# Seven conditioning groups moved between a sum of squares and its root, and whole-block low parts throughout the u sections

### What is the reference?

```python
for l in range(DEPTH):                                  # 2 layers
    mod = silu(c) @ ada_w[l] + ada_b[l]                 # conditioning: (1024 -> 6*1024) per sequence
    sh1, sc1, g1, sh2, sc2, g2 = split(mod, 6)
    h = rmsnorm(x, norm_mix_g[l]) * (1 + sc1) + sh1
    x = x + g1 * mixer_l(h)                             # layer 0: ab_w_in, ab_w_out; layer 1: hg_w_in, hg_w_out
    h = rmsnorm(x, norm_ffn_g[l]) * (1 + sc2) + sh2
    x = x + g2 * peer(h, peer_wq[l], peer_keys[l], peer_u[l], peer_v[l])
y = rmsnorm(x, final_norm_g)
```

### Which lines change?

Groups 0, 1, 2 are computed between the sum of squares of norm 1 and its root's return (bank 6, 7, 5), groups 4 and 5 in the same place of norm 2, groups 10 and 11 in that of norm 3. Their weights are loaded whole, 2048 KB a group, into free parts of the big buffer: three at the end of the retention mixer, two in the last quarter of `v0`, two at the end of HGRN2. Their rows are copied by ACT after the first block of the following stage, turned by PE between its third and fourth block (`turn_gap`), and their columns written by ACT at blocks 4 to 6. The five groups left (3, 6, 7, 8, 9) stay in the octets of `u0`, now the first five of nine; `ab_out` and `wq0` have none, and blocks 48 to 71 of `u0` (and 40 to 47 but for two turns) run without conditioning. The low part of every u block is now one instruction.

```diff
-OCTETS = (LATE - 2) // 2
+GAPS = ((0, 1, 2), (4, 5), (10, 11))
+IN_U = (3, 6, 7, 8, 9)
+GAP_READ = (3, 5, 7)
...
+            def load_gap(b):
+
+                for n, g in enumerate(GAPS[b]):
+                    pool.dma_start(gap_w[b][:, n], t["ada_w"][1][4 * g:4 * g + 4].rearrange("s p d -> p s d")).then_inc(gap_landed[n], 16)
...
+                pool.wait_ge(gap_full, GAP_READ[2 * l])
                 if l == 0:
-                    for g in (1, 2):
-                        next_half(g, 0)
-                        next_half(g, 1)
+                    pool.wait_ge(gap_turned, 1)
...
             pool.wait_ge(ada_read, 2 * 12)
-            next_half(0, 0)
-            next_half(0, 1)
+            pool.wait_ge(mixer_done, 1)
+            pool.wait_ge(state_stored, 64)
+            load_gap(0)
             peer(0)
+            pool.wait_ge(w_made, 105)
+            load_gap(1)
...
             pool.dma_start(t["hg_p"], h_out).then_inc(state_stored, 16)
+            load_gap(2)
             peer(1)
...
+            def gap_out(b, block):
+
+                done = GAP_READ[b] - len(GAPS[b])
+                if block == 1:
+                    for n in range(len(GAPS[b])):
+                        act.wait_ge(gap_full, done + n + 1)
+                        act.activation(gap_rows[n], ps[:, GAP_BANK[n], :], ACT.Copy).then_inc(gap_row, 1)
+                elif 4 <= block < 4 + len(GAPS[b]):
+                    g = GAPS[b][block - 4]
+                    act.wait_ge(gap_turned, b + 1)
+                    for q in range(4):
+                        c, lo = 4 * g + q, NS * (4 * (block - 4) + q)
+                        ins = act.activation(mod[:, c, :], ps[:, 7, lo:lo + NS], ACT.Identity, bias=ada_b[:, 1, c:c + 1])
+                    ins.then_inc(gap_read, 1)
...
-            def split_low(name, i, s, whole=False):
+            def split_low(name, i, s):
 
                 if (nxt := after(name, i, s)) is not None:
-                    (low_whole if whole else low)(nxt[0], nxt[2], (s + 1) % 4)
+                    (low_whole if nxt[2][0] == "u" else low)(nxt[0], nxt[2], (s + 1) % 4)
...
-            def linear(name, src, entry, together=False):
+            def linear(name, src, entry, gap=None):
 
                 step = linear_step(name, src, entry=entry)
-                if together:
+                if gap is not None:
                     first_two(name, entry)
-                    for s in (2, 3):
-                        linear_step(name, src)(0, s)
+                    linear_step(name, src)(0, 2)
+                    turn_gap(gap)
+                    linear_step(name, src)(0, 3)
...
+            def condition_gap(b):
+
+                if b == 0:
+                    pe.wait_ge(glue_free, made.at(-2))
+                for n in range(len(GAPS[b])):
+                    pe.wait_ge(gap_landed[n], 16 * (b + 1))
+                    for k in range(KC):
+                        lo = GROUP * (k % 4)
+                        ins = pe.matmul(ps[lo:lo + GROUP, GAP_BANK[n], :], cs[:, NS * k:NS * k + GROUP],
+                                        gap_w[b][:, n, k // 2, ROWS * (k % 2):ROWS * (k % 2) + ROWS], start=k < 4, stop=k >= 4, skip_group_check=True)
+                    ins.then_inc(gap_full, 1)
+
+            def turn_gap(b):
+
+                pe.wait_ge(gap_row, GAP_READ[b])
+                for n in range(len(GAPS[b])):
+                    for q in range(4):
+                        lo = NS * (4 * n + q)
+                        ins = pe.matmul(ps[:, 7, lo:lo + NS], gap_rows[n][:, P * q:P * q + P], pick_rows[:], start=True, stop=True,
+                                        skip_group_check=True)
+                ins.then_inc(gap_turned, 1)
...
             def peer(l):
                 sum_squares(squares, 2 * l + 1)
-                if l == 0:
-                    first_two("wq0", 3)
-                    octet(linear_step("wq0", hs), 0, 1, begun=2)
-                    octet(linear_step("wq0", hs), 1, 2)
-                else:
-                    linear("wq1", hs, 6, together=True)
+                condition_gap(2 * l)
+                linear(f"wq{l}", hs, 3 * l + 3, gap=2 * l)
...
-                    octet(step, 0, 3)
-                    with pe.Fori(1, OCTETS) as o:
-                        octet(step, o, o + 3)
+                    octet(step, 0, 0)
+                    with pe.Fori(1, len(IN_U)) as o:
+                        octet(step, o, o)
+                    for s in range(RING):
+                        step(2 * len(IN_U), s)
+                        if s < 2:
+                            turn(len(IN_U) - 1, s)
+                    section(pe, "u0", step, groups=(2 * len(IN_U) + 1, LATE - 2))
...
             peer(0)
             sum_squares(squares, 2)
-            linear("hg_in", hs, 4, together=True)
+            condition_gap(1)
+            linear("hg_in", hs, 4, gap=1)
```

More of the change, by code:

```diff
@@ L278, in trunk @@
         squares = Region(r2.at).take(KC, T)
+        gap_w = [Region(N_KEYS * T_PROMPT - U_SLOTS * D_MODEL if b != 1 else 72 * T_PROMPT).take(len(GAPS[b]), RING, D_MODEL) for b in range(3)]
+        gap_rows = [oh[:, n % 2, ROWS * (n // 2):ROWS * (n // 2) + ROWS] for n in range(3)]
+        GAP_BANK = (6, 7, 5)
         gates = big[:, 0:N_KEYS * T_PROMPT].rearrange("p (e t) -> p e t", t=T_PROMPT)
@@ L675, in peer @@
                 act.wait_ge(state_stored, 64 if l == 0 else 80)
-                if l == 0:
-                    for octet in range(2):
-                        copy_out("wq0", query, ACT.Copy, (2 * octet, 2 * octet + 1), between=lambda n: next_layer(octet, n % 8))
-                        copy_out("wq0", query, ACT.Copy, (2 * octet + 1, 2 * octet + 2))
-                else:
-                    copy_out("wq1", query, ACT.Copy, (0, WQ // 4))
+                for i in range(2):
+                    copy_out(f"wq{l}", query, ACT.Copy, (i, i + 1), between=lambda n: gap_out(2 * l, n))
+                copy_out(f"wq{l}", query, ACT.Copy, (2, WQ // 4))
                 name, before = f"u{l}", EXP // RING * l
@@ L705, in peer, with octet @@
                     act.sem_inc(gate_free, 2)
[L707 removed]
+                    def octet(o, k, g):
                         for n in range(8):
[L709 removed]
+                            if k is not None:
+                                next_layer(k, g, n)
                             expert_in(o * 2 + n // 4, n % 4)
[L711 to L713 removed]
+                    octet(0, None, None)
+                    octet(1, 0, IN_U[0])
+                    with act.Fori(2, len(IN_U)) as o:
+                        octet(o, o - 1, o + (IN_U[1] - 2))
+                    octet(len(IN_U), len(IN_U) - 1, IN_U[-1])
+                    section(act, name, expert_in, groups=(2 * len(IN_U) + 2, LATE - 2))
                 else:
@@ L796, in beside @@
                     exps(0, (2 * (n - 5 * RING), 2 * (n - 5 * RING) + 1))
-            copy_out("hg_in", proj1, ACT.Silu, (0, 2))
+            for i in range(2):
+                copy_out("hg_in", proj1, ACT.Silu, (i, i + 1), between=lambda n: gap_out(1, n))
             copy_out("hg_in", proj1, ACT.Sigmoid, (2, 4))
@@ L2003, in peer @@
                     step(LATE - 2, s)
-                    if l == 0 and s < 2:
-                        turn(ADA // RING - 1, s)
                 pe.wait_ge(picks_ready, l + 1)
@@ L2068, in _ @@
             pe.wait_ge(ada_read, 2 * 12)
-            octet(linear_step("ab_out", hs, entry=2, order=(4, 5, 6, 7, 0, 1, 2, 3)), 0, 0)
+            step = linear_step("ab_out", hs, entry=2, order=(4, 5, 6, 7, 0, 1, 2, 3))
+            for b in range(OUT):
+                step(b // RING, b % RING)
             peer(0)
             sum_squares(squares, 2)
-            linear("hg_in", hs, 4, together=True)
+            condition_gap(1)
+            linear("hg_in", hs, 4, gap=1)
             hgrn()
```

50 lines of the change are left out of this document (26 added, 24 removed).

### What did one profiled run look like?

The page is one execution under the profiler, slowest core; times in us unless marked ns, Lnnn a source line. Parts: engine busy times, 40 slices in busy tenths (PEclk is TensorE's granted clock), DMA queues, the critical chain, the costliest instruction groups (busy, mean ns, idle before and its releaser), DMA issues. The chain is left out here.

```text
span 2306.8 us, 56961 instructions
## 1 busy us (share of the span) xinstructions
PE 2196.4 (95%) x18892; PEld 2093.0 (91%) x18892; DVE 1756.2 (76%) x3957; ACT 1202.2 (52%) x2458; POOL 237.5 (10%) x249
## 2 busy tenths in 40 slices
PE   6999899999999999999899788999999999999998
PEld 4888899999999999999798568999999998999997
DVE  3547469997998678887746656499989995788876
ACT  4324454455555455555556434565565554555554
POOL 2001002330000001210000110011200000022100
PEclk9989999999999999999999569999999999999999
DMA  9756569997555779986443124489975557799964
GB/s 353 253 179 235 183 218 367 369 377 247 166 170 185 274 242 321 321 289 229 145 152 122 56 83 156 135 295 301 319 243 163 167 172 261 229 312 320 313 230 135
DMA packets 200478, 535.37 MB, mean 232 GB/s; under 512 B 22320, under 2 KB 88032, under 8 KB 199232
## 3 DMA queue, kind: packets, MB, share of 16 engines
q1 hardware_dynamic: 165888, 401.81, 51.4%
q0 software_dynamic: 34496, 132.36, 17.1%
HBM read 489.87 MB, written 44.21 MB: 232 GB/s over the span
## 5 line engine op out<-in xcount | busy, mean ns | idle before, releaser
L1623 PE MATMUL ps<-hs,spl 128*128 128x256 f32 (+1 forms) x3936 | 1143.8, 291 | 50.6 <-issue 19.9
L1624 PE MATMUL ps<-hs,spl 128*128 128x256 f32 (+1 forms) x3936 | 1130.6, 287 | 0.0
L1625 PE MATMUL ps<-hs,spl 128*128 128x256 f32 (+1 forms) x3936 | 1128.1, 287 | 0.0
L559 ACT ACTIVATE spl<-raw 128x512 fp32r<-128x512 f32 x984 | 614.5, 630 | 517.1 <-PE ps L1625 492.8
L1623 PEld LDWEIGHTS ps<-hs,spl 128*128 128x128 f32 x3936 | 754.2, 192 | 85.5 <-issue 52.6
L906 DVE TENSOR_TENSOR spl<-raw,spl 128x512 fp32r<-128x512 f32 x840 | 564.7, 688 | 313.5 <-ACT spl L559 303.1
L1624 PEld LDWEIGHTS ps<-hs,spl 128*128 128x128 f32 x3936 | 753.6, 191 | 0.2
L1625 PEld LDWEIGHTS ps<-hs,spl 128*128 128x128 f32 x3936 | 751.5, 191 | 0.0
L1623 PE MATMUL ps<-hs,tail 128*128 128x256 f32 x1024 | 291.9, 285 | 3.5 <-ACT acts L689 2.4
L1624 PE MATMUL ps<-hs,tail 128*128 128x256 f32 x1024 | 290.1, 283 | 0.0
L1625 PE MATMUL ps<-hs,tail 128*128 128x256 f32 x1024 | 288.4, 282 | 0.0
(11 more groups left out here) (284 smaller groups left out, 2114.2 us busy)
## 6 DMA issues: line engine op xcount, KB each, us to landing
raw<-in_peer_u SPq DMA_DIRECT2D x256, 512.0 KB, 4.5
raw<-in_peer_v SPq DMA_DIRECT2D x256, 512.0 KB, 4.3
act_spill<-acts SPq DMA_DIRECT2D x256, 128.0 KB, 4.1
acts<-act_spill SPq DMA_DIRECT2D x256, 128.0 KB, 3.8
oh<-in_ada_w POOLq DMA_DIRECT2D x48, 512.0 KB, 6.4
big<-in_ada_w POOLq DMA_DIRECT2D x8, 2048.0 KB, 10.5
raw<-in_peer_wq SPq DMA_DIRECT2D x32, 512.0 KB, 3.5
raw<-in_hg_w_in SPq DMA_DIRECT2D x32, 512.0 KB, 3.5
```

The lines of the kernel that those rows point to most:

```text
L559: act.activation(operand(name, slot)[:, 0, cols], raw[:, slot, cols], ACT.Copy).then_inc(high_ready, 1)
L1623: pe.matmul(out, weights[:, 0, cols], high, start=start, stop=False, skip_group_check=True)
L1624: pe.matmul(out, weights[:, 0, cols], low, start=False, stop=False, skip_group_check=True)
L1625: return pe.matmul(out, weights[:, 1, cols], high, start=False, stop=stop, skip_group_check=True)
```

### How long did it take before?

| | |
|---|---|
| median of 3 runs | 2309.82 us (2307.88 to 2312.63) |
| the profiled execution's own time | 2308.56 us |
| its span, first to last instruction | 2306.8 us |
| mean granted TensorE clock | 0.963 of full speed |
| HBM read, written | 489.87 MB, 44.21 MB (232 GB/s over the span) |
| the matmuls of lines 1623 to 1625, operand in `spl` | 1143.8 + 1130.6 + 1128.1 us busy |
| condition products of layer 1, line 1690 | 25.6 us busy, 192 instructions |
| turns of layer 1, line 1729 | 12.5 us busy, 96 instructions |

### What was expected?

PE, busy for 95% of the span, was taken as the bound, with DVE limiting part of u0. Terms -1.1 - 1.5 - 1.8 + 3.0 - 4.7 - 9.9 + 1.4 + 0.4 + 0.3 = -13.9 us gave 2295.9 us, range 2289 to 2302.

### Did it help?

Change in run time: -0.59%.

The changed kernel takes 2294.39 us, median of six runs (2289.98 to 2299.03), beside 2308.65 for the kernel before on the same chip (2304.05 to 2312.63, six runs): ratio 0.9941, 95% interval 0.9928 to 0.9954. It is faster by 0.5 to 0.6%; the forecast, 2295.9 from 2309.82, is a ratio of 0.9940.

What follows compares the result with a forecast made beforehand.

Steps and rivals of the forecast that it cites:

- ab_out: In ab_out: loses both conditions of group 0, one between linear blocks, one where PE waits anyway; -1.1 us.
- Norm 1 and `wq0`: At norm 1: first blocks -1.5 us, junction -1.8, turns +3.0; in wq0: four conditions and two turns leave, -4.7.
- `u0`: In u0: PE loses 14.1 us of conditions and turns, 4.1 become waits for DVE's low parts; -9.9 us.
- the 3 to 5 named as a sign of being right: In u0, octets 5 to 8: waits for low parts of 3 to 5 us in sum would show the forecast right.
- rivals 1 (-14.1) and 2 (-2.0): In u0: first, PE alone sets pace, 2291.7 us, chance 0.08; second, DVE does, only end turns gained, 2303.8, chance 0.08.
- Rival 3: At the three norms: the fill doesn't hold the clock, together +10.9 us, 2306.8; chance 0.07.
- Norm 3: At norm 3: two groups hidden, turns +2.0 us, clock expected to hold half the time, -1.6; net +0.4.
- norm 2: At norm 2: two groups hidden, turns +2.0 us, clock mostly not held, -0.6; net +1.4.
- Whole low parts: u blocks' low part in one instruction: nothing on the path, at worst 0.6 us a block.
- Rival 4: At norm 1: loads land late, PE stands before wq0; slower by 0.2% if three take 53 us; chance 0.05.
- The loads late in `v0`: At v0's end: 4.2 MB more take 23 us of transfer without loss at spare bandwidth; +0.3 us, near nothing.
- a wait for a load late in `v0`: Late in v0: such a wait by PE was named beforehand as showing the forecast wrong.

Runs made afterwards that it cites:

- e1: Changed kernel with groups 4 and 5 loaded late in v0 in eight 512 KB pieces instead of two 2 MB loads; ratio 0.9928 to the kernel before.
- e5: Changed kernel with groups 4 and 5 put back from norm 2 into the octets of u0; ratio 0.9934 to the kernel before.
- e7: Changed kernel with the fill at norm 2 run in three steps instead of one piece; ratio 0.9923 to the kernel before.
- e8: Changed kernel with each fill product at the three norms cut to 32 of 512 columns; norm 1 to the scores 63.75 us, run once.
- e11: e10 with the turns right behind the first two blocks and ACT's row copies before the read-out; 2294.28 us, ratio 0.9924 to the kernel before.
- e12: e11 with group 9 also moved from u0 to norm 2, loaded in twelve pieces, groups whole; 2292.24 us, ratio 0.9917 to the kernel before.
- e9: Changed kernel timed again, unedited; 2300.68 us, ratio 0.9952 to the kernel before.
- e3: Changed kernel without the five groups still conditioned in u0, nor their loads, copies and turns; u0 240.15 us, run once.
- e6: Changed kernel with 960 of 1024 columns left out of the top-k dot products in both layers; u0 244.84 us, run once.
- e4: Changed kernel with low parts of u behind the top-k made in two halves again; ratio 0.9923 to the kernel before.
- e10: Changed kernel with the load in eight pieces and norm 2's fill in four pieces; 2294.61 us, ratio 0.9926 to the kernel before.

### Why was the prediction right, and which step failed?

- **ab_out**: 27.65 us before, 27.49 after, where the clock fell for 3.4 us inside it. In the nine profiles of the changed kernel and its variants without that fall (e1 to e5, e7, e8, e11, e12) it takes 26.5: -1.2, forecast -1.1.
- **Norm 1 and `wq0`**: -1.4 (two blocks in 6.6 for 8.0), -1.85 at the junction, then +2.9 of turns (2.7 in e9): as forecast. The total is -5.3 in e9 against -5.0, which leaves some -4.8 for the groups that left `wq0`, forecast -4.7; in the first profile -3.8, by the clock's fall behind the turns.
- **`u0`**: -10.1 and -9.6 against -9.9. Both halves came out: from the last condition at 435.06 to the picks at 543.62 are 108.6 us, where a condition, 36 blocks of 2.855 and two turns need 104.8; so 3.8 us are lateness, forecast 4.1. Of it 2.4 are waits for low parts, a little under the 3 to 5 named as a sign of being right, and 0.5 a wait for ACT. It stands late, from block 65 on, not spread over octets 5 to 8. e3 and e6 show that DVE's time is the limit; with -10 measured, rivals 1 (-14.1) and 2 (-2.0) are out.
- **Rival 3** falls: the clock held at norms 1 and 3. **Norm 3** is better than the forecast (-0.8 against +0.4), since the clock held all the way, in this profile and in each of the others but that of the narrow fill; **norm 2** as forecast "mostly not": it fell, `hg_in` +2.1 and +0.4 against +1.4.
- **Whole low parts**: 0, by e4.
- **Rival 4** was nearer than its price said. The three loads landed one after the other, as forecast, but at 212.6, 221.8 and 232.2 instead of by 225: POOL issued them from 201.8 on, and each took 9 to 11 us of the queue instead of 8.7 (the view of POOL's line 474 at norm 1, each landing from its own issue):

```profile
L474 POOL DMA_DIRECT2D big<-in_ada_w x3: 742/758/761, 201.8 to 203.3; - x3
...
DMA to landing us min/median/max: 10.8/19.3/28.9
```

  PE works on the first two groups until 235.3, so 3 us of cover were left; in e8, whose fill is short, PE waited for the third load.
- **The loads late in `v0` are the step that failed.** The prediction had 228 GB/s in use of 412 seen, took the 23 us of transfer as "without loss", and put +0.3. The transfer came out (21.3 us from the first issue to the last landing); that it is without loss did not. It filled the DMA engines (0.99 busy), and single reloads of `acts` beside it took up to 12.7 us. Earlier in `v0` of the kernel before reloads of up to 7.2 us left PE no wait, so there is some slack, but not that much. The prediction had named a wait for a load late in `v0` as a sign of being wrong. Cut by blocks, the kernels show what it cost (us from the start of one block to the start of another):

| loaded for norm 2 | blocks 80 to 99 of `v0` | blocks 100 to 126 |
|---|---|---|
| nothing (before; e5) | 57.27; 57.27 | 77.30; 77.30 |
| two 2 MB loads (the changed kernel; e9) | 57.27; 57.27 | 82.04; 81.76 |
| eight pieces, the first four at once (e1; e10; e11) | 58.63; 59.05; 58.31 | 77.30; 77.30; 77.30 |
| twelve pieces, the first six at once (e12) | 62.16 | 77.30 |

So the two loads cost 4.7 and 4.5 us, four pieces at once 1.0 to 1.8, six at once 4.9, and the pieces that went out singly, some 11 us apart, nothing. The rest of the 5.5 and 5.3 us is early in `v0`, before the loads.

So most of the terms held to within 0.4 us (norm 2 on the mean of the two profiles), norm 3 came out 1.2 better, and one term was off by more than 4. With the falls of the clock in `ab_out`, behind the turns and early in `v0` left out, the stages that the change touches gave -1.2 - 5.3 - 9.8 + 4.6 + 1.3 - 0.8 = -11.2 us (by the two profiles as they are -7.2 and -10.4), against -13.9 forecast and -14.3 and -11.2 by the two pairs of medians. That the first pair hit the forecast so closely is luck: the run-to-run variation, and not the arithmetic, made up for the loads.

Open: why the clock falls behind the turns, in `ab_out` or early in `v0` in one execution and not in another. Of the ten profiles with the turns behind block 2 (the changed kernel and e1 to e9) three show the fall there; whether the turns bring it about was not settled.

### What carries over to other kernels?

Before work is moved under a wait, price its transfer too: not by free bandwidth but by the longest landing that a small, just-in-time transfer beside it can bear; a large load goes out in pieces, and the pieces apart from each other, for several issued at once act like one large load. Work in a gap of the bounding engine pays twice when it also keeps that engine's clock, so it is best laid where the idle time before the next work is short. And an engine that is busy for 76% of the span can be the bound of a stretch: in e3 taking 16.4 us off the busiest one returned 8.5.

### What did the runs show of the hardware?

- Four strips of 32 output rows of an fp32 product run side by side: 48 instructions 5.36 us, the 12 of one strip 5.34; with one strip alone the granted clock stayed at 1.00 at norms 1 and 3; with products of 32 columns and 4 us of idle behind them it fell to 0.50.
- Two 2 MB loads from POOL's queue took the landing of 128 KB reloads on SP's queue from 3.1 to 12.7 us at most, and the two longest of them (in the changed kernel's first profile) landed within 0.4 us behind the loads; beside single pieces of 512 KB some 11 us apart (e1) they took 5.1 at most.
- The same HGRN code took 125.8 to 133.3 us. The windows over it give the granted clock, first in e1, then in e9:

```profile
1238.90:1364.70 125.80, 100.38 (x1249) 72.74 (x1249) 70.31 (x147) 57.78 (x191) 25.12 (x25) 0.64 0.26 89
```

```profile
1244.70:1378.00 133.30, 107.76 (x1249) 77.31 (x1249) 69.30 (x147) 57.80 (x191) 24.97 (x25) 0.59 0.25 84
```

These 7.5 us between two profiles are nearly the 9 us by which the six runs of the changed kernel differ; a gain of 1 or 2 us is read from stages, not from times.
